# The gather for the next expert moved in front of the last two weight rows, and its turn put first

## The diff under test

In TensorE's program the gather for the next expert stands between row group 5 and row group 6 of the up product, with the waits that it needs, and no longer behind row group 7. Behind the scatter, the gathered tokens are now turned first and the activation second. ScalarE copies the gathered tokens out of the accumulator before it takes the sigmoid, and no longer behind it. Sizes, transfers and their order on the queue are the same.

```diff
             def expert(turn, turn_next):
 
+                act.wait_ge(gathered, turn_next)
+                a.activation(xg_rows, xg_ps, ACT.Copy).then_inc(xg_ready, 1)
                 act.wait_ge(lin_ready, turn)
                 a.activation(sigm, lin, ACT.Sigmoid, scale=1.702).then_inc(sig_ready, 1)
-                act.wait_ge(gathered, turn_next)
-                a.activation(xg_rows, xg_ps, ACT.Copy).then_inc(xg_ready, 1)
                 act.wait_ge(act_turned, turn)
...
                 for k in range(KD):
+                    if k == KD - 2:
+                        pe.wait_ge(sel_ready, turn)
+                        if last_turn is not None:
+                            pe.wait_ge(gselT_ready, last_turn)
+                        gather().then_inc(gathered, 1)
                     own = odd and k < ODD
...
-                pe.wait_ge(sel_ready, turn)
-                if last_turn is not None:
-                    pe.wait_ge(gselT_ready, last_turn)
-                gather().then_inc(gathered, 1)
                 if last_turn is not None:
                     pe.wait_ge(y_ready, last_turn)
...
+                pe.wait_ge(xg_ready, turn_next)
+                turn_block(xg_ps, xg_rows).then_inc(xg_turned, 1)
                 pe.wait_ge(act_ready, turn)
                 turn_block(y_ps, act_rows).then_inc(act_turned, 1)
-                pe.wait_ge(xg_ready, turn_next)
-                turn_block(xg_ps, xg_rows).then_inc(xg_turned, 1)
```

## The program it belongs to

```python
def _moe(h, router_w, router_b, w1, b1, w2, b2):
    logits = (h @ router_w + router_b).astype(jnp.float32)
    top_val, top_idx = lax.top_k(logits, TOP_K)
    gate = jax.nn.softmax(top_val, axis=-1)
    comb = jnp.sum(jax.nn.one_hot(top_idx, N_EXPERTS, dtype=jnp.float32) * gate[..., None],
                   axis=-2).astype(h.dtype)
    out = jnp.zeros_like(h)
    for e in range(N_EXPERTS):
        gu = h @ w1[e] + b1[e]
        g_lin, up = jnp.split(gu, 2, axis=-1)
        g_lin = jnp.minimum(g_lin, SWIGLU_LIMIT)
        up = jnp.clip(up, -SWIGLU_LIMIT, SWIGLU_LIMIT)
        act = (up + 1.0) * (g_lin * jax.nn.sigmoid(SWIGLU_ALPHA * g_lin))
        out = out + comb[..., e:e + 1] * (act @ w2[e] + b2[e])
    return out
```

## Baseline

| what | before |
|---|---|
| median of 3 executions | 1141.32 us (1140.9 to 1141.72) |
| the profiled execution, its own time | 1141.82 us |
| its span in the trace | 1140.1 us |
| TensorE busy | 1084.2 us (95%) |
| VectorE busy | 287.8 us (25%) |
| ScalarE busy | 159.3 us (14%) |
| moved by the weight queue | 434.18 MB |
| TensorE waiting for expert weights | 23.3 us (ring) and 11.4 us (stream) |

### One profiled run, no edit

How to read it: one execution, slowest core, us unless ns; L and a number is a source line. 1 busy time by engine, 2 the same in 40 slices (tenths; PEclk the granted TensorE clock), 3 DMA queues, 4 the chain that set the end, 5 groups by cost and what they waited for, 6 DMA issues and landing times.

```text
span 1140.1 us, 12837 instructions
## 1 busy us (share of the span) xinstructions
PE 1084.2 (95%) x5315; PEld 491.3 (43%) x5315; DVE 287.8 (25%) x582; ACT 159.3 (14%) x250; POOL 43.7 (4%) x62
## 2 busy tenths in 40 slices
PE   9999999999999999999999999999999999999996
PEld 8999854333333333333333333333333333333345
DVE  4755114122221211211111122221212111111154
ACT  4546203000100000000000000100000000000044
POOL 0160040000000000000000000000000000000000
PEclk9999999999999999999999999999999999999999
DMA  8654878999999999999999999999999999999960
GB/s 273 208 151 161 364 271 315 420 431 433 425 425 430 431 428 431 430 427 431 430 429 428 414 429 430 432 425 431 428 429 429 431 429 429 431 430 428 431 286 37
DMA packets 45454, 437.51 MB, mean 384 GB/s; under 512 B 4620, under 2 KB 20504, under 8 KB 24184
## 3 DMA queue, kind: packets, MB, share of 16 engines
q1 hardware_dynamic: 44360, 434.18, 91.3%
q0 software_dynamic: 1072, 3.02, 0.9%
HBM read 436.14 MB, written 1.05 MB: 383 GB/s over the span
## 4 chain that ended last, share of the span: by engine, by line
PE 56%; DMA 40%; ACT 1%; DVE 1%; issue 1%; SPq 0%; DVEq 0%; ACTq 0%
PE bank L1392 23%; DMA ring<-in_exp_w 22%; DMA stream<-in_exp_w 16%; PE bank L1431 9%; PE bank L1115 7%; PE bank L1360 3%; PE bank L1339 2%; PE bank L1265 2%; DMA stream<-in_ple_gate_w 2%; PE bank L1463 2%; PE bank L1233 1%; PE bank L1244 1%; PE bank L1346 1%; ACT work L677 1%; PE bank L1149 1%; DMA gain<-in_norm_g 1%
## 5 line engine op out<-in xcount | busy, mean ns | idle before, releaser
L1392 PE MATMUL bank<-ring,work 128*64 128x512 f32 x1280 | 292.6, 611 | 23.3 <-DMA ring<-in_exp_w 23.3
L1431 PE MATMUL bank<-ring,work 128*64 128x512 f32 x1024 | 226.8, 595 | 6.5 <-ACT work L677 6.5
L1392 PEld LDWEIGHTS bank<-ring,work 128*64 128x64 f32 x1280 | 93.0, 140 | 212.9 <-issue 175.7
L1392 PE MATMUL bank<-stream,work 128*64 128x512 f32 x768 | 173.1, 608 | 11.4 <-DMA stream<-in_exp_w 11.4
L1431 PEld LDWEIGHTS bank<-ring,work 128*64 128x64 f32 x1024 | 70.7, 137 | 140.5 <-issue 127.9
L673 ACT ACTIVATE work<-work 128x512 f32<-128x512 f32 x32 | 20.2, 630 | 762.7 <-DVE work L984 762.7
L1392 PEld LDWEIGHTS bank<-stream,work 128*64 128x64 f32 x768 | 58.8, 140 | 117.9 <-issue 117.9
L980 DVE CAST pick<-half_ident 128x128 fp32r (+1 forms) x32 | 7.3, 227 | 403.1 <-PE bank L1392 403.1
L1115 PE MATMUL bank<-parts 128*128 128x256 f32 x672 | 81.6, 283 | 0.0
L1115 PEld LDWEIGHTS bank<-parts 128*128 128x128 f32 x672 | 80.8, 192 | 0.7 <-issue 0.7
L959 DVE COPY work<-bank 128x512 f32<-128x512 f32 x32 | 22.1, 691 | 211.5 <-PE bank L1431 211.5
(11 more groups left out here) (209 smaller groups left out, 649.3 us busy)
## 6 DMA issues: line engine op xcount, KB each, us to landing
ring<-in_exp_w SPq DMA_DIRECT2D x116, 2048.0 KB, 21.4
ring<-in_exp_w SPq DMA_DIRECT2D x14, 4096.0 KB, 25.0
stream<-in_exp_w SPq DMA_DIRECT2D x14, 4096.0 KB, 24.9
stream<-in_exp_w SPq DMA_DIRECT2D x20, 2048.0 KB, 25.9
stream<-in_w_in SPq DMA_DIRECT2D x15, 1024.0 KB, 6.1
ring<-in_w_out SPq DMA_DIRECT2D x2, 2048.0 KB, 10.3
stream<-in_ple_gate_w SPq DMA_DIRECT2D x2, 2048.0 KB, 21.3
stream<-in_w_branch_pool SPq DMA_DIRECT2D x1, 2048.0 KB, 8.1
```

The source lines that it names most:

```text
L1392: last = mm(ps[q * SLOT:(q + 1) * SLOT, :], xgT[:, k % 4, k // 4, :], rows[:, n * HALF:(n + 1) * HALF], start=False, stop=(k == KD - 1), s ...
L1431: last = mm(y_ps[q * SLOT:(q + 1) * SLOT, :], actT[:, k % 4, k // 4, :], w2u[:, k % 2, q * HALF:(q + 1) * HALF], start=(k == 0), stop=(k = ...
```

## Expected

The prediction took the weight queue to bound the experts. It summed 1141.3 + 1.0 (last expert) - 0.6 (half of the gap near 640 us) = 1141.7 us, within 1140.3 to 1143.4.

## Timing with the edit

Run time stayed within half a per cent, up by 0.17%.

| | before | after |
|---|---|---|
| median (18 executions each) | 1141.32 us | 1143.68 us (1142.61 to 1145.3) |
| ratio | 1 | 1.0017, 95% interval 1.0011 to 1.0024 |
| profiled execution, its own time | 1141.82 us | 1143.59 us |
| its span | 1140.1 us | 1141.9 us |

What follows compares the result with a forecast made beforehand.

Steps and rivals of the forecast that it cites:

- The weight queue bounds the experts, so savings and losses inside a turn are mostly taken up by waits: Expert stage: DMA share 1.01 at 431 GB/s; TensorE's changes reach the end only where the queue runs dry or after the last landing.
- A turn without a wait for weights 0.9 us longer, one that waits for row group 6 0.8 us shorter: TensorE's turns: 5.9 us with the gather against 5.0, about 0.9 longer; a wait hides the gather, 0.8 shorter.
- The last turn, which waits for no weights behind its first rows, about 1.0 us longer: Last expert: starts when its rows land, then waits no more, so about +1.0 us at the end.
- The gap near 640 us, half of 1.3 us to come back: Dry weight queue near 640 us, about 1.3 us lost; its possible return weighed half, -0.6 us.
- The condition given, TensorE's clock: Turns before 640 us: gap stays unless the gather in the wait keeps TensorE's clock up; then 1.3 us come back.
- The rival for slower: Row groups 6/7 released later: queue dry another 1.7 us, last expert starts at lower clock (1.8); about 1145 us; chance 0.14.

## Review

### Why the prediction was right in its direction and too small

The forecast was 1141.7 us, 0.4 above before, within 1140.3 to 1143.4. Measured were 1143.68 us beside 1141.32 (18 executions each), ratio 1.0017 (1.0011 to 1.0024), which makes 1143.3 of the time before. The median itself is 0.3 us above the range. It is slower but by less than 0.2%, which the forecast gave 0.78.

**The main cause** is that the gather now stands in front of VectorE's activation instead of beside it, and this counts in two of the 32 turns. In the last turn it adds 0.99 us (28.15 against 27.16 from the turn's first matmul to the last scatter). In the first it delays the loads of the next down weights by 1.7 us (20.47 against 18.75 us behind that turn's first load), the queue of weight loads runs dry (320 GB/s from 214 to 218 us where the kernel before moved 442), and the last turn starts about 0.8 us later. With the old order put back in just these two turns the kernel took 1141.77 us beside 1141.82, ratio 0.9997 (0.9988 to 1.0006), with the new order still in the 30 others. With it put back in the last turn alone the ratio was 1.0010 (1.0001 to 1.0019); with the new order in the first turn alone it was 1.0011 (1.0001 to 1.0022).

- **The weight queue bounds the experts, so savings and losses inside a turn are mostly taken up by waits**: held. The queue moved 429 GB/s from 200 to 1075 us in both kernels, and the new order in 30 turns made no difference beyond 0.1%.
- **A turn without a wait for weights 0.9 us longer, one that waits for row group 6 0.8 us shorter**: held. 27.81 against 26.81 us from one down product to the next; in a waiting turn, from the start of row group 6 to the down product, 7.93 us (600.70 to 608.63) against 8.66 (540.70 to 549.36): 0.73 less.
- **The last turn, which waits for no weights behind its first rows, about 1.0 us longer**: held, 0.99.
- **The first turn** was left out of the sum, and this is the step that failed; it is worth about 0.8 us. The argument took the queue to be full except near 640 us, and the 0.9 us of an ordinary turn for every turn. The first turn has no scatter; in the old order the gather and four bias matmuls (1.13 us) took just as long as VectorE's activation (from row group 7 to the down product 4.3 us before and 4.25 after), so the move of the gather cost its full 1.72 us, and there the queue had, by estimate, less than 1 us of work left: in the kernel before four loads of 4.9 us each from 193.79 reach to 213.3, and the next one was issued at 212.54.
- **The gap near 640 us, half of 1.3 us to come back** (-0.6): failed as a term of the sum. One trace was taken for the kernel. A second trace of the kernel before moved 426 GB/s from 640 to 644 us where the first moved 291. The condition given, TensorE's clock, fits the three traces with the old order in these turns: the gap came where the 16 matmuls at 599 us took 5.35 us, and not in the two where they took 3.65. How often that happens is open.
- **The rival for slower** (the later release of row groups 6 and 7 leaves the queue dry, and the last turn starts at the lower clock): its first half did not happen in the kernel after. The load into the room of row groups 6 and 7 did come 1.7 us later in the first turn, but the queue still had work then; it was the down weights' loads behind it that came too late. Its second half did not happen in the trace of the kernel after either, but did in the kernel with the turns alone swapped, at 1.70 us.

Corrected, the sum is 1141.3 + 1.0 (last turn) + 0.8 (first turn, from five traces) = 1143.1, and the interval of the ratio, 1142.6 to 1144.1 us, holds it. How much the first turn costs in one execution varies: counted from a transfer issued at 84 us, ahead of the experts, the last turn started at 988.8 to 989.4 us in three traces with the new order in the first turn, against 988.25 and 988.45 in two without. No run here tells what sets it.

### What to carry to other kernels

Work moved into a wait for data pays only in the turns that have that wait; where it stood beside another engine's chain, it comes onto the path in all others. In a loop bound by a queue, look at the turns that the queue does not absorb: the first, whose buffers decide whether the queue ever runs empty, and the last, behind the last landing. And look for a short dry stretch in a second trace before it enters a sum.

### What the hardware showed

The kernel before had 21 waits for expert weights on TensorE. Of the 12 waits of 2.17 to 2.52 us, 9 were followed by matmuls at the lower clock (1.2 GHz), so that 16 took up to 5.35 us instead of 3.65; of the 9 waits of 0.53 to 1.17 us, none. In the kernel with the turns alone swapped the clock also fell behind some waits of 1.84 to 2.03 us, and in the one with the gather alone moved behind one of 1.70 us. In the kernel after the gather fills part of these waits: 15 are left, of 0.52 to 1.51 us, and none was followed by the lower clock. The granted clock from 599 to 605 us, before and after:

```profile
599.00:605.00 6.00, 5.69 (x20) 1.82 (x22) 0.52 (x2) 0.00 (x0) 0.00 (x0) 0.72 1.02 434
```

```profile
599.00:605.00 6.00, 4.74 (x23) 1.54 (x22) 0.83 (x2) 0.60 (x1) 0.00 (x0) 1.00 1.01 429
```

Nine times 1.70 us, 15.3 us by estimate, is more than enough for the 13.1 us by which the up products became shorter (465.7 to 452.6 us). Almost none of it shows in the time, since the queue set the pace in these turns. The Trainium skill's page "TensorE: Matmul & The Clock Gate", section "HAM oscillation — how this bites in real kernels", tells of the same thing: a wait for data between two bursts of matmuls puts the clock back to 1.2 GHz for the next one, there every time. The trace agrees for 9 of the 12 longer waits, and for none of the shorter ones.
